# Hybrid decoder layer: reordering the cached-key attention of the sample tile and the norm-and-transpose of h, each with a second buffer

## What was changed

The cached-key attention is cut into pieces (load, casts, TR, ST, PV). TR of the odd sequence of a pair now stands between ST and PV of the even one, and its copy goes into a second `kcT2` buffer. Load, casts and TR of the next pair still stand behind PV of the odd sequence. `norm_transpose_h` is cut in two: part 1 (statistics and scaled copy) stays behind the tile's addition, part 2 (transposes, multiplies) of the previous tile follows it, that is, behind the matmuls and the addition of the tile in hand; the last tile's part 2 comes behind the loop. `xsb` gets a second buffer, which lies in the space of `X`.

```diff
+        kcT2b = [kcT2, Sb[0:64, 5696:6208].rearrange("p (h t) -> p h t", t=128)]
...
-                for sg in range(8):
...
-                    for s_ in range(2):
-                        b = 2 * sg + s_
-                        fns = [TRP(tp[0:64, h * 128:(h + 1) * 128], ckd[:, s_, h * 64:(h + 1) * 64], ident) for h in range(4)]
-                        P.group("pe", fns, reads=[t_ckd, t_const, t_const2], writes=[t_tp])
-                        P.op("dve", CP(kcT2, tp[0:64, 0:512].rearrange("p (h t) -> p h t", t=128)), reads=[t_tp], writes=[t_kcT2])
...
+                def TR(b):
+                    s_ = b % 2
+                    fns = [TRP(tp[0:64, h * 128:(h + 1) * 128], ckd[:, s_, h * 64:(h + 1) * 64], ident) for h in range(4)]
+                    P.group("pe", fns, reads=[t_ckd, t_const, t_const2], writes=[t_tp])
+                    P.op("dve", CP(kcT2b[b % 2], tp[0:64, 0:512].rearrange("p (h t) -> p h t", t=128)), reads=[t_tp], writes=[t_kcT2b[b % 2]])
...
+                load(0); cast(0); castv(0)
+                TR(0)
+                for b in range(16):
+                    ST(b)
+                    if b % 2 == 0:
+                        TR(b + 1)
+                    PV(b)
+                    if b % 2 == 1 and b + 1 < 16:
+                        load((b + 1) // 2); cast((b + 1) // 2); castv((b + 1) // 2)
+                        TR(b + 1)
...
                     if s == 3 and not debug:
-                        norm_transpose_h(li)
+                        hn_part1(li)
+                        if li > 0:
+                            hn_part2(li - 1)
+                if s == 3 and not debug:
+                    hn_part2(nct - 1)
                 release_slab()
...
-        def norm_transpose_h(li):
+        xsbs = [xsb, X[:, 0:1024].bitcast(BF16)]
+        t_xsbs = [t_xsb, t_xsb2]
+
+        def hn_part1(li):
+            b = li % 2
             ssq = st8[:, 0:1]
             src = hbuf[:, li, :]
             P.op("dve", MSET(ssq, 0.0), writes=[t_st8])
-            P.op("act", ACTF(xsb[:, :], src, AF.Square, accum=ssq), reads=t_h[li], writes=[t_xsb, t_st8])
+            P.op("act", ACTF(xsbs[b][:, :], src, AF.Square, accum=ssq), reads=t_h[li], writes=[t_xsbs[b], t_st8])
             rstd_from_ssq(ssq, rall[:, 0:1], float(D), 1)
-            P.op("act", ACTF(xsb[:, :], src, AF.Copy, scale=rall[:, 0:1]), reads=t_h[li] + [t_rall], writes=[t_xsb])
+            P.op("act", ACTF(xsbs[b][:, :], src, AF.Copy, scale=rall[:, 0:1]), reads=t_h[li] + [t_rall], writes=[t_xsbs[b]])
+
+        def hn_part2(li):
+            b = li % 2
             for h0 in (0, 8):
-                fns = [TRP(tp[:, (c - h0) * 128:(c - h0 + 1) * 128], xsb[:, c * 128:(c + 1) * 128], ident) for c in range(h0, h0 + 8)]
-                P.group("pe", fns, reads=[t_xsb, t_const, t_const2], writes=[t_tp])
+                fns = [TRP(tp[:, (c - h0) * 128:(c - h0 + 1) * 128], xsbs[b][:, c * 128:(c + 1) * 128], ident) for c in range(h0, h0 + 8)]
+                P.group("pe", fns, reads=[t_xsbs[b], t_const, t_const2], writes=[t_tp])
                 P.op("dve", TT(xnT[:, h0:h0 + 8, li * 128:(li + 1) * 128], tp[:, :].rearrange("p (c t) -> p c t", t=128),
```

More of the change, by code:

```diff
@@ L320, in build_program @@
         t_xsb = Tr()
+        t_xsb2 = Tr()
         t_tp = Tr()
@@ L337, in build_program @@
         t_ckf, t_cvf, t_ckd, t_cva, t_kcT2 = Tr(), Tr(), Tr(), Tr(), Tr()
+        t_kcT2b = [t_kcT2, Tr()]
         t_xr, t_yb, t_sgt = [Tr(), Tr()], [Tr(), Tr()], [Tr() for _ in range(4)]
@@ L612, in C3_sample_cache, with load, cast, castv @@
                 P.op("dve", MSET(PTz, 0.0), writes=[t_PTz])
-                for sg in range(8):
+                def load(sg):
                     P.dma("sp", ckf, ck[2 * sg:2 * sg + 2].rearrange("s k e -> k s e"), ds_ck, writes=[t_ckf])
                     P.dma("sp", cvf, cv[2 * sg:2 * sg + 2].rearrange("s k e -> k s e"), ds_cv, writes=[t_cvf])
+                def cast(sg):
                     P.op("act", ACTF(ckd, ckf, AF.Copy), reads=[t_ckf], writes=[t_ckd])
+                def castv(sg):
@@ new lines, in TR, with ST @@
+                def TR(b):
[3 more added lines that the diff above has]
+                    P.op("dve", CP(kcT2b[b % 2], tp[0:64, 0:512].rearrange("p (h t) -> p h t", t=128)), reads=[t_tp], writes=[t_kcT2b[b % 2]])
+                def ST(b):
+                    kc, kct = kcT2b[b % 2], t_kcT2b[b % 2]
+                    fns = [MM(Bk[1][:, 0:128], ident, m_cache, True, False)]
+                    for h in range(16):
+                        fns.append(MM(Bk[1][:, h * 8:(h + 1) * 8], kc[:, h // 4, :], qT_[:, h, b * 8:(b + 1) * 8], False, h == 15))
+                    P.group("pe", fns, reads=[kct, tqT_, t_const, t_const2], writes=[t_B[1]])
+                    P.op("act", ACTF(PTz[:, :, b * 8:(b + 1) * 8], Bk[1][:, 0:128].rearrange("p (h i) -> p h i", i=8), AF.Exp, scale=0.125),
+                         reads=[t_B[1]], writes=[t_PTz])
@@ new lines, in PV @@
+                def PV(b):
+                    s_ = b % 2
+                    fns = []
+                    for h in range(16):
+                        bank, btr, c0 = head_slot(h)
+                        fns.append(MM(bank[:, c0:c0 + 72], PTz[:, h, :], cva[:, s_, h // 4, :], False, b == 15))
+                    P.group("pe", fns, reads=[t_PTz, t_cva], writes=[t_B[2], t_B[3], t_B[4]])
+                    P.op("act", MSET_ACT(PTz[:, :, b * 8:(b + 1) * 8]), reads=[], writes=[t_PTz])
+                load(0); cast(0); castv(0)
@@ L818, in norm_transpose_h @@
                      reads=[t_tp, t_const, t_const2], writes=[t_xnT[li]])
+        def norm_transpose_h(li):
+            hn_part1(li)
+            hn_part2(li)
         def MSET_ACT(ap):
```

## What the kernel has to compute

```python
xn = rmsnorm(x)
q, k, v, u, g = split(xn @ w_in)            # q, k normed per head and rotated
a   = sink_attention(q, k, v)               # prompt: a window of 128 keys
                                            # sample: 128 cached keys + the 8 new ones
sgo = u * (causal(sg_w) @ g + sg_b)         # spatial gate on chunks of 128 rows
h   = x + concat(rmsnorm(a), rmsnorm(sgo)) @ w_o
hn  = rmsnorm(h)
y   = h + (silu(hn @ w_gate) * (hn @ w_up)) @ w_down
# D_MODEL 2048, D_FF 5632, 16 query heads and 4 key heads of 64
```

## The kernel as it stood

| | us |
|---|---|
| median of 3 runs | 2175.04 |
| the profiled execution: its time / span of its slowest core | 2172.94 / 2171.4 |
| TensorE matmul busy in the span | 1635.1 (75%) |
| stretch 1226 to 1332 (sample tile's attention): PE busy, granted clock, DMA share | 52.48, 0.50, 0.35 |
| stretch 407 to 470 (last w_o slab, first group): the same | 26.85, 0.73, 0.63 |
| stretch 1498 to 1576 (last w_o slab, second group): the same | 36.63, 0.68, 0.34 |
| one tile's h-norm on ScalarE: Square, sum, Ln, Exp, scaled copy | 1.91, 0.19, 0.20, 0.20, 2.00 |
| eight transposes on TensorE / multiply on VectorE behind them | 1.01 / 1.23 |
| addition of x on VectorE | 0.69 |
| load of cached keys / values, issue to landing (median) | 3.1 / 3.5 |

### One profiled run, no edit

One profiled execution on the slowest core, in us unless ns is written; L12 is line 12 of the kernel. 1 busy time (PEld: TensorE's weight loads), 2 busy tenths in 40 slices (PEclk: granted clock), 3 DMA queues, 4 the chain that ended last, 5 costly groups with the idle time before them and its releaser, 6 DMA issues.

```text
span 2171.4 us, 24726 instructions; the slowest of 8 cores (2155.1 to 2171.4 us)
## 1 busy us (share of the span) xinstructions
PE 1635.1 (75%) x9316; PEld 868.1 (40%) x9316; DVE 437.6 (20%) x818; ACT 368.0 (17%) x644; POOL 157.3 (7%) x185
## 2 busy tenths in 40 slices
PE   0356586668998998981556556867499999999997
PEld 0123333333443443431223243333266547754763
DVE  0243412110120011011344411321211121111112
ACT  0322353120000000001312214610310000100100
POOL 0000000000101111100000000000000100001010
PEclk9977698879999999996767657988799999999999
DMA  9940528946898998989330520688138896888766
GB/s 164 186 69 1 78 37 127 166 59 97 131 141 133 139 138 134 139 142 187 78 56 1 75 62 20 88 127 154 26 50 117 122 141 103 121 128 126 109 103 131
DMA packets 201346, 228.26 MB, mean 105 GB/s; under 512 B 4816, under 2 KB 189904, under 8 KB 199760
## 3 DMA queue, kind: packets, MB, share of 16 engines
q0 software_dynamic: 183248, 185.15, 59.3%
q1 hardware_dynamic: 17984, 41.53, 6.8%
HBM read 401.32 MB, written 14.42 MB: 191 GB/s over the span
## 4 chain that ended last, share of the span: by engine, by line
PE 47%; DMA 26%; DVE 10%; ACT 9%; issue 7%; DVEq 0%; ACTq 0%; POOLq 0%; SPq 0%; POOL 0%
PE ps_bk L130 22%; PE ps_mm L130 18%; DMA sb_ring<-w_up 8%; DMA sb_S<-xs 5%; DMA y<-sb_S 4%; ACT sb_xsb L145 4%; PE ps_tp L134 4%; DMA sb_ring<-w_gate 3%; PE ps_tp L130 3%; DVE sb_X L149 3%; DMA sb_ring<-w_down 3%; DMA sb_X<-xs 2%; DVE sb_Hreg L149 2%; ACT L145 1%; DVE sb_xnT L149 1%
## 5 line engine op out<-in xcount | busy, mean ns | idle before, releaser
L130 PE MATMUL ps_bk<-sb_xnT,sb_ring 128*128 128x320 bf16 (+1 forms) x2464 | 398.2, 322 | 0.0
L130 PEld LDWEIGHTS ps_bk<-sb_xnT,sb_ring 128*128 128x128 bf16 x2464 | 241.1, 98 | 150.0
L130 PE MATMUL ps_mm<-sb_xnT,sb_ring 128*128 128x512 bf16 (+1 forms) x1408 | 267.2, 348 | 42.8 <-DMA sb_ring<-w_up 39.7
L130 PE MATMUL ps_mm<-sb_ring,sb_xnT 128*128 128x512 bf16 x1024 | 261.3, 419 | 3.9 <-ACT sb_X L145 3.5
L134 PE MATMUL ps_tp<-sb_mk,sb_xsb 128*128 128x128 bf16 x448 | 50.5, 282 | 280.7 <-ACT sb_xsb L145 193.4
L130 PE MATMUL ps_mm<-sb_ring,sb_mixT 128*128 128x512 bf16 x984 | 234.3, 399 | 24.3 <-DVE sb_Hreg L149 14.6
L130 PE MATMUL ps_bk<-sb_ring,sb_mixT 128*128 128x512 bf16 x984 | 216.8, 381 | 6.8 <-DMA sb_ring<-w_down 5.7
L130 PEld LDWEIGHTS ps_mm<-sb_xnT,sb_ring 128*128 128x128 bf16 x1408 | 139.7, 100 | 163.5 <-issue 60.3
L130 PEld LDWEIGHTS ps_mm<-sb_ring,sb_xnT 128*128 128x128 bf16 x1024 | 106.8, 107 | 148.4 <-issue 55.5
L130 PEld LDWEIGHTS ps_mm<-sb_ring,sb_mixT 128*128 128x128 bf16 x984 | 99.4, 102 | 154.2 <-issue 53.3
L134 PEld LDWEIGHTS ps_tp<-sb_mk,sb_xsb 128*128 128x128 bf16 x448 | 38.9, 127 | 297.1 <-issue 295.9
(11 more groups left out here) (78 smaller groups left out, 1012.9 us busy)
## 6 DMA issues: line engine op xcount, KB each, us to landing
sb_ring<-w_gate POOLq DMA_DIRECT2D x44, 1024.0 KB, 11.6
sb_ring<-w_up POOLq DMA_DIRECT2D x44, 1024.0 KB, 11.0
sb_ring<-w_down POOLq DMA_DIRECT2D x32, 1024.0 KB, 10.6
sb_ring<-w_in POOLq DMA_DIRECT2D x28, 1024.0 KB, 13.0
sb_ring<-w_o POOLq DMA_DIRECT2D x16, 1024.0 KB, 10.7
sb_ring<-w_down POOLq DMA_DIRECT2D x16, 768.0 KB, 10.3
sb_X<-xs SPq DMA_DIRECT2D x10, 1024.0 KB, 9.1
sb_S<-xs SPq DMA_DIRECT2D x36, 256.0 KB, 6.0
```

Of the source, the lines that this page charges most:

```text
L130: return lambda e: e.matmul(out, lhsT=lhsT, rhs=rhs, start=start, stop=stop, skip_group_check=True)
```

## Forecast, written ahead of the run

Latency was taken as the bound: serial chains through PE, ScalarE and VectorE, PE busy half the time or less. Gains of 11 + 22 + 29 = 62 us gave 2113 us, with 2100 to 2133 in 8 cases of 10.

## Timing with the edit

Faster: a run takes 3.2% less time than it did.

The kernel after takes 2108.82 us (median of 8 runs) beside 2178.2 us for the kernel before (10 runs): a ratio of 0.9684, with a 95% interval of 0.9662 to 0.9707, or some 69 us. The medians hold a few executions in which one die ran slow; the ratio leaves them out. The profiled execution took 2111.46 us, with a span of 2109.9 us.

A forecast was written before the change was run, and what follows sets the result against it.

The forecast's parts named there:

- 11 for the cached keys: Cached-key attention: second scores start 2.6 us after the first, not 3.99; about 1.4 us from each of 8 pairs.
- 22 and 29 for the h-norm: H-norm, last w_o slab: some 7.8 us a tile; first group gains three steps of about 7 us, second four.
- Both places: Cached-key attention and h-norm: latency-bound, PE, ScalarE and VectorE running one after the other, PE busy half the time or less.
- The 3.99 us: Cached-key attention before: within a pair, the second sequence's scores start 3.99 us after the first's.
- the first term: First group's h-norm: three steps of about 7 us, a gain of 22 us.
- The gain reaches the end: Behind both h-norm steps: first group's weight stream shifts, second group's FFN is mostly PE's; all 62 us kept, 2113 us.
- its rival: First group's FFN: weight stream does not shift, 22 us lost, 2135 us; no chance stated.
- Slower: H-norm: additions awaiting x delay the next matmuls, 17 us or more a tile; without cache gain 2192 us; chance 0.02.

## Looking back

### Why the prediction was right

The main cause of the measured gain is the shorter norm-and-transpose of h (h-norm) in the last w_o slab of both groups, where TensorE waits less: from the first Square of h to the FFN the mean over the cores fell from 54.2 to 31.0 us in the first group and from 69.2 to 37.3 us in the second, 55.1 us together. The cached-key attention fell from 79.1 to 64.5 us, 14.6 us. The sum is 69.7 us; the kernel fell by about 69 us (ratio 0.9684). Each part was also run by itself: with the h-norm cut in two in the first group alone the ratio was 0.9884 (25 us), in the second group alone 0.9861 (30 us), and with the cached keys in the new order alone, in one buffer, 0.9929 (15 us). The product of the three is 0.9677.

The forecast was a gain of 62 us, added up from 11 for the cached keys and 22 and 29 for the h-norm. All three terms were too small, by 7.7 us together.

Point by point:

- *Both places are bound by chains through three engines, with TensorE waiting.* Right. After the change TensorE does the same work, 9316 matmuls, busy 1626.0 us where it was 1635.1; what went is mostly its waiting.
- *Putting the odd sequence's transposes into the wait for Exp saves 1.4 us in each pair, 11 us in all.* The mechanism is right; the term was 3.6 us too small. It took the second scores to start when PV ends, 2.6 us behind the first. They start 2.28 us behind them, 0.93 us after PV's first matmul: they need nothing of PV, and PV's listed 1.12 us reach over the start of what follows. The 3.99 us were the first pair's; the two pairs behind it had 4.28 and 4.08. The step from the odd PV to the next pair shrank a little too, from 3.75 to 3.64 us. A pair went from 9.27 to 7.42 us in the timelines, 1.85 us for each of eight pairs.
- *A tile's h-norm goes from 14.4 and 15.1 us to 7.8, for 22 and 29 us.* The mechanism is right; the terms were 1 and 3 us too small. The 22 is also a slip: three times 14.4 - 7.8 is 20 us, so by its own numbers the first term was 3 us too small. A tile in the steady step takes 6.22 us, 1.6 us less than forecast, and two durations make nearly all of that: the prediction carried over 4.6 us for 16 matmuls and 1.0 us for eight transposes from a TensorE that stood still between tiles. With the gaps closed the same matmuls take 3.62 us and the transposes 0.61 us, and the slow ones are left where the long waits are (1.01 us for transposes behind waits of 5.70 and 3.33 us, 5.64 us for the matmuls that come soon after the first of these). The granted clock of that stretch on the same core rose from 0.69 to 0.75 of full speed in the first group and from 0.68 to 0.76 in the second. The page "TensorE: Matmul & The Clock Gate" of the Trainium skill (section "What's actually happening") says that the array runs at 1.2 or at 2.4 GHz, the higher rate when it has been busy; these rows agree, 0.61 and 1.01 us for the same eight transposes being the quick and the slow kind. The terms missed by less than 1.6 us for each of three and four steps because the first tiles do not run in the steady step: the first and the last addition are 21.11 us apart in the first group after (43.39 before) and 27.56 in the second (58.59 before), 7.04 and 6.89 us a tile on core 3. So two errors, tiles taken too slow and first steps taken too short, partly cancelled, which is luck.
- *The gain reaches the end, since the weight ring is full while TensorE waits.* Right, and the runs tell it from its rival. The first FFN waits for weights (34.3 us of TensorE's waits before, core 3, are for loads of w_up), and had the stream gone at its own pace, the first group's part would have been lost. With that part alone the kernel was 25 us faster, and the stretch from that FFN's start to the next group's first load of x measured 528.6 us, against 530.9 before. GpSimd's queue, which loads the weights, waits with a full ring until 26.4 us behind that FFN's first matmul before and 26.7 us with this part alone, so the loads move with the FFN. With the second group's part alone its FFN took 578.9 us (579.2 before), and 30 us reached the end. In the whole change's profile the first stretch was 536.2 us, the longest of the seven profiled executions (526.8 to 536.2); the two others with that group's cut h-norm had 528.6 and 529.9, and the four without it 526.8 to 534.4, so it is not laid to the change; what made it longer is open. It does make that one execution a poor measure of the gain: the cores' mean span fell by 62.2 us between the two profiles, where the timing of many executions gives 69.
- *Slower, if the additions that wait for x held back the multiplies and these the next matmuls.* It did not come about: in the steady step the additions wait for the matmuls (2.23 us), and on core 3 only the first two of each group wait for x (3.67 and 1.09 us, 7.59 and 0.70 us), ahead of any transposes of that slab. (17 us a tile against 14.4 and 15.1, over three and four steps, would have been 15 us, 2190 us and not the 2192 stated.)

The second buffers are the smaller part of the change. With the cached keys in the new order and one `kcT2` buffer their stage takes the same 64.7 us as with two. With one `xsb` buffer, the transposes still behind the next tile's matmuls, 45.4 of the 55.1 us of the h-norm remain. So the order of the instructions gave some 60 us of the 69.7 (14.4 and 45.4), and the second `xsb` buffer 9.7 us, read from the steps.

### What to carry to other kernels

Where a chain of small steps runs through several engines that execute in order, first put work of the next item into the waits of the present one; ask of each second buffer which wait it takes away, since the order may already have taken it away. A saved wait on TensorE can be worth more than its length, since the matmuls beside it can get quicker: they did in the h-norm (16 matmuls in 3.62 us and not 4.5 to 5.7) and did not in the cached-key attention, so look at the granted clock of the stretch. A gain ahead of a stage that waits for weights is kept, as here, if the loads are held back by buffers that this same stage frees.

### What the runs showed of the hardware

The same eight transposes took 1.01 us at the start and the end of one stretch of 31 us of one core and 0.61 us in its middle, and the same 16 matmuls 5.64 and 3.62 us. The wait just before an instruction does not tell which: transposes behind a wait of 1.48 us took 1.01 us at 423.29 and 0.61 us at 438.26. The first came 2.5 us behind TensorE's wait of 5.70 us, the second in the part where no wait was over 1.71 us.

In the cached-key attention the granted clock was 0.50, the lower of the two levels, before and after, although TensorE was busy for 44.04 of 79.10 us before and for 42.74 of 64.40 us after; its waits in the rows shown after are of 0.67 to 1.07 us. The prediction did not ask for a higher clock there, and the gain of that part is all order.

```profile
1244.30:1323.40 79.10, 44.04 (x623) 33.79 (x622) 11.69 (x26) 15.18 (x43) 0.00 (x0) 0.50 0.27 64
416.70:470.20 53.50, 22.58 (x112) 11.90 (x112) 11.90 (x14) 17.64 (x20) 3.49 (x4) 0.69 0.57 89
1507.30:1576.00 68.70, 30.07 (x144) 15.45 (x144) 15.04 (x18) 22.04 (x25) 1.75 (x2) 0.68 0.25 43
```

These are the busy times by stretch of the kernel before on core 3 (window, length, busy us and count of PE, weight loads, VectorE, ScalarE, GpSimd, then granted clock, DMA share, GB/s), for the cached keys and the two h-norm steps; the same stretches after:

```profile
1233.20:1297.60 64.40, 42.74 (x623) 33.39 (x622) 11.67 (x25) 15.14 (x43) 0.00 (x0) 0.50 0.23 67
416.00:447.20 31.20, 15.20 (x96) 8.52 (x96) 11.86 (x14) 17.51 (x20) 3.49 (x4) 0.75 0.86 131
1477.00:1514.70 37.70, 20.02 (x129) 11.03 (x130) 14.83 (x18) 21.94 (x25) 2.62 (x3) 0.76 0.49 82
```

VectorE and ScalarE are busy as long as before in each of the three; the stretches are shorter around them. TensorE's counts fall in the two h-norm steps (112 to 96 and 144 to 129), as the second tile's 16 matmuls now run ahead of the first Square, while x is awaited. An estimate from these rows: with 3.6 us for those 16 matmuls added, TensorE was busy 18.8 and 23.6 us after, 4 and 6 us less than before. So of the 22 and 31 us that the two steps lost on this core, 4 and 6 us are quicker matmuls, 3.6 us each the matmuls that moved into an earlier wait, and the rest saved waits.
